# Four weight units of each expert stage loaded into buffers outside the ring

### What is the reference?

```python
def hier_moe(h, gw, gb, ew, eb, w1, w3, w2):
    gp = jax.nn.softmax((h @ gw + gb).astype(jnp.float32), axis=-1)
    g_val, g_idx = lax.top_k(gp, 1)
...
    e_val, e_idx = lax.top_k(ep, TOP_K_IN_GROUP)
...
    for gi in range(N_GROUPS):
        hid = jax.nn.silu(h @ w1[gi]) * (h @ w3[gi])
        hid = hid.reshape(B, L, EXPERTS_PER_GROUP, EXPERT_HIDDEN) * gates[:, :, gi, :, None]
        out = out + hid.reshape(B, L, GROUP_HIDDEN) @ w2[gi]
    return out
```

### What was edited?

Units 12 to 15 of the first group in each stage (the last four of w1 and w3) no longer pass through the ring, so that a stage takes 92 places in it instead of 96, and the following units move up. Units 12 and 13 go to the two halves of `hT`, once TensorE has turned the logits; units 14 and 15 go to `A_SL` (with the start of the buffers behind it) and `A_YS`, once the row table is built and the addresses are written. They have semaphores of their own. TensorE waits for these and reads the units in the same order as before; ScalarE waits for the last w1 product before the first silu of group 0. Amount of data and of arithmetic stay as they were.

```diff
--- before.py
+++ after.py
@@ -233,11 +233,25 @@
 
 
 
+AHEAD_UNITS = (12, 13, 14, 15)
+MOE_UNITS = 3 * EXPERTS - len(AHEAD_UNITS)
+
+
+def ring_place(m):
+
+    return m if m < AHEAD_UNITS[0] else m - len(AHEAD_UNITS)
+
+
+def unit_at(r):
+
+    return r if r < AHEAD_UNITS[0] else r + len(AHEAD_UNITS)
+
+
 U_GROUPS_E = (8, 12, 20, 28, 36, 44)
 U_ADA = (0, 4, 16, 24, 32, 40, 48, 52, 56, 60, 64, 68)
 U_WOUT_E = 72
 U_MOE0 = 76
-U_WIN_O = U_MOE0 + 3 * EXPERTS
+U_WIN_O = U_MOE0 + MOE_UNITS
 U_WOUT_O = U_WIN_O + 48
 U_MOE1 = U_WOUT_O + 16
 
...
+        s_ahead = [sem(f"ahead_weights_in{i}") for i in range(len(AHEAD_UNITS))]
         s_y_in, s_comb = [sem(f"expert_rows_in{t}") for t in range(4)], sem("tile_combined")
         s_first = sem("first_expert_weighted")
         s_dec_in, s_dec = sem("decay_in"), sem("decay_ready")
@@ -474,11 +489,29 @@
             if 0 <= m < 6:
                 eng.wait_ge(s_wout, m + 1)
             elif was >= U_MOE1:
-                experts_read(eng, 1, was - U_MOE1)
+                experts_read(eng, 1, unit_at(was - U_MOE1))
             elif U_MOE0 <= was < U_WIN_O:
-                experts_read(eng, 0, was - U_MOE0)
+                experts_read(eng, 0, unit_at(was - U_MOE0))
             elif was >= 0:
                 done(eng, last_reader(was))
+
+        def ahead_unit(i):
+
+            return (hT[:, 0:4, :].rearrange("p k n -> p (k n)"), hT[:, 4:8, :].rearrange("p k n -> p (k n)"),
+                    A(A_SL, UNIT), A(A_YS, UNIT))[i]
+
+        def moe_unit(layer, m):
+
+            if m in AHEAD_UNITS:
+                return ahead_unit(AHEAD_UNITS.index(m))
+            return unit((U_MOE0, U_MOE1)[layer] + ring_place(m))
+
+        def moe_arrived(eng, layer, m):
+
+            if m in AHEAD_UNITS:
+                eng.wait_ge(s_ahead[AHEAD_UNITS.index(m)], 16 * (layer + 1))
+            else:
+                arrived(eng, (U_MOE0, U_MOE1)[layer] + ring_place(m))
 
         def pack_number(layer, g, p):
 
@@ -581,22 +614,32 @@
 
                 for g in range(GROUPS):
                     for m in range(3 * PER_GROUP):
-                        n = u0 + 3 * PER_GROUP * g + m
                         if g == 0 and m in (8, 12):
 
                             for t in (range(2), range(2, 4))[m == 12] if layer == 0 else range(2) if m == 12 else ():
                                 sp.wait_ge(s_h2, 4 * layer + t + 1)
                                 sp.dma_start(h2_d[layer][t * P:(t + 1) * P, :], A(A_H2[layer] + t * D, D)
                                              ).then_inc(s_h2_out, 16)
-                        room(sp, n)
+                        ahead = g == 0 and m in AHEAD_UNITS
+                        if ahead:
+                            if m == 12:
+                                done(sp, job("logits", layer))
+                            elif m == 14:
+                                done(sp, job("table", layer))
+                                sp.wait_ge(s_addr, layer + 1)
+                            landed = s_ahead[m - 12]
+                        else:
+                            n = u0 + ring_place(3 * PER_GROUP * g + m)
+                            room(sp, n)
+                            landed = arrived_s[n % RING]
+                        to = moe_unit(layer, 3 * PER_GROUP * g + m)
                         if m < 2 * KC:
                             k, w = divmod(m, 2)
-                            sp.dma_start(unit(n), (moe_w1, moe_w3)[w][layer, g, k * P:(k + 1) * P, :]
-                                         ).then_inc(arrived_s[n % RING], 16)
+                            sp.dma_start(to, (moe_w1, moe_w3)[w][layer, g, k * P:(k + 1) * P, :]).then_inc(landed, 16)
                         else:
                             e = m - 2 * KC
-                            sp.dma_start(unit(n), moe_w2[layer, g, HIDDEN * e:HIDDEN * (e + 1), :].rearrange(
-                                "(p k) n -> p (k n)", k=2)).then_inc(arrived_s[n % RING], 16)
+                            sp.dma_start(to, moe_w2[layer, g, HIDDEN * e:HIDDEN * (e + 1), :].rearrange(
+                                "(p k) n -> p (k n)", k=2)).then_inc(landed, 16)
 
             def overflow(layer):
                 S = SLOTS[layer]
@@ -1037,6 +1080,8 @@
 
                 rows_turned(0)
                 for g in range(GROUPS):
+                    if g == 0:
+                        done(act, job("w13", layer, 0, 0, PACKS[layer] // 2 - 1))
                     for b in range(PACKS[layer] // 2):
                         n = job("w13", layer, g, 0, b)
                         done(act, n)
@@ -1472,7 +1517,7 @@
 
                 rows_turned(0)
                 for g in range(GROUPS):
-                    u0 = (U_MOE0, U_MOE1)[layer] + 3 * PER_GROUP * g
+                    m0 = 3 * PER_GROUP * g
                     for w in range(2):
                         for b in range(PACKS[layer] // 2):
                             begin(pe, job("w13", layer, g, w, b))
@@ -1481,7 +1526,7 @@
                             taken(pe, job("xt", layer, g, p, half))
                     for k in range(KC):
                         for w in range(2):
-                            arrived(pe, u0 + 2 * k + w)
+                            moe_arrived(pe, layer, m0 + 2 * k + w)
                             for p in range(PACKS[layer]):
                                 n = job("w13", layer, g, w, p // 2)
                                 c = 256 * (p % 2)
@@ -1489,7 +1534,7 @@
                                     e = per * p + i
                                     ins = pe.matmul(bank(n)[S * i:S * (i + 1), c:c + HIDDEN],
                                                     A(A_XGT + p * D + k * P + S * i, S),
-                                                    unit(u0 + 2 * k + w)[:, HIDDEN * e:HIDDEN * (e + 1)],
+                                                    moe_unit(layer, m0 + 2 * k + w)[:, HIDDEN * e:HIDDEN * (e + 1)],
                                                     start=(k == 0 and p % 2 == 0), stop=(k == KC - 1),
                                                     skip_group_check=True)
                                 if k == KC - 1 and p % 2:
@@ -1507,7 +1552,7 @@
                     for p in range(PACKS[layer]):
                         taken(pe, job("ht", layer, g, p))
                         for i in range(per):
-                            arrived(pe, u0 + 2 * KC + per * p + i)
+                            moe_arrived(pe, layer, m0 + 2 * KC + per * p + i)
                         for half in range(2):
                             n = job("w2", layer, g, p, half)
                             begin(pe, n)
@@ -1515,8 +1560,8 @@
                                 for i in range(per):
                                     ins = pe.matmul(bank(n)[S * i:S * (i + 1), :],
                                                     A(A_HIDT + p * 256 + k * P + S * i, S),
-                                                    unit(u0 + 2 * KC + per * p + i)[:, D * k + 512 * half:
-                                                                                    D * k + 512 * (half + 1)],
+                                                    moe_unit(layer, m0 + 2 * KC + per * p + i)[
+                                                        :, D * k + 512 * half:D * k + 512 * (half + 1)],
                                                     start=(k == 0), stop=(k == 1))
                             ins.then_inc(full_s[n % BANKS], 1)
```

### What does the profiler show before the change?

One profiled execution on the slowest core, in us unless ns is written; L12 is line 12 of the kernel. 1 busy time (PEld: TensorE's weight loads), 2 busy tenths in 40 slices (PEclk: granted clock), 3 DMA queues, 4 the chain that ended last, 5 costly groups with the idle time before them and its releaser, 6 DMA issues.

```text
span 1239.9 us, 14606 instructions
## 1 busy us (share of the span) xinstructions
PE 960.6 (77%) x6112; PEld 619.4 (50%) x6112; DVE 376.7 (30%) x668; ACT 289.9 (23%) x446; POOL 147.8 (12%) x164
## 2 busy tenths in 40 slices
PE   4799998889859887777358999999986656655640
PEld 2577775444447443434147887878775422212210
DVE  2642135542541010100386624242625210100003
ACT  4411224421111010100262443434511010100002
POOL 2301013100030202010113020202100100000000
PEclk9799999999979999999868999999998686767776
DMA  9937778990539999999760614242575599999973
GB/s 343 314 118 277 275 277 305 406 390 18 186 119 418 418 421 419 421 420 421 265 223 26 204 53 151 70 134 97 178 285 227 193 424 419 421 421 421 420 293 126
DMA packets 89596, 341.39 MB, mean 275 GB/s; under 512 B 10876, under 2 KB 35960, under 8 KB 63288
## 3 DMA queue, kind: packets, MB, share of 16 engines
q1 hardware_dynamic: 78024, 314.86, 64.8%
q0 software_dynamic: 11504, 25.56, 6.3%
HBM read 336.02 MB, written 16.94 MB: 285 GB/s over the span
## 4 chain that ended last, share of the span: by engine, by line
PE 54%; DMA 33%; DVE 7%; SPq 2%; ACT 2%; issue 2%; POOLq 0%; POOL 0%; DVEq 0%; ACTq 0%
PE bank L1187 39%; DMA ring<-in_moe_w_dram 30%; PE bank L1490 4%; PE bank L1516 3%; PE bank L1216 3%; PE bank L1193 3%; DMA ring<-in_ada_w_dram 1%; DMA arena<-y_d 1%; SPq L540 1%; PE bank L1350 1%; DVE stat L1712 1%; DMA arena<-h_d,gidx 1%; SPq L594 1%; ACT arena L900 1%; DMA y_d<-arena,sidx 0%
## 5 line engine op out<-in xcount | busy, mean ns | idle before, releaser
L1490 PE MATMUL bank<-ring,arena 128*64 128x256 f32 (+1 forms) x2048 | 212.2, 445 | 78.7 <-DMA ring<-in_moe_w_dram 76.6
L1490 PEld LDWEIGHTS bank<-ring,arena 128*64 128x64 f32 (+1 forms) x2048 | 109.9, 136 | 180.8 <-DMA ring<-in_moe_w_dram 126.0
L1516 PE MATMUL bank<-ring,arena 128*64 128x512 f32 (+1 forms) x512 | 103.6, 724 | 56.9 <-DMA ring<-in_moe_w_dram 56.9
L1187 PE MATMUL bank<-ring_parts,hT_parts 128*128 128x512 f32 x352 | 128.5, 395 | 3.1 <-DVE arena_parts L2163 3.1
L1187 PE MATMUL bank<-hT_parts,ring_parts 128*128 128x512 f32 (+1 forms) x288 | 107.3, 373 | 0.0
L1781 DVE TENSOR_TENSOR ring_parts<-ring,ring_parts 128x2048 fp32r<-128x2048 f32 x36 | 81.1, 2289 | 51.5 <-ACT ring_parts L923 51.5
L1187 PE MATMUL bank<-bc_gate_parts,ring_parts 128*128 128x512 f32 (+1 forms) x288 | 90.7, 383 | 7.7 <-DVE hT_parts L1772 5.2
L923 ACT ACTIVATE ring_parts<-ring 128x2048 fp32r<-128x2048 f32 x44 | 81.9, 1904 | 57.0 <-DMA ring<-in_w_in_e_dram 45.4
L1187 PE MATMUL bank<-ring_parts,arena_parts 128*128 128x512 f32 x288 | 94.5, 392 | 0.0
L2063 DVE TENSOR_TENSOR arena<-bank,arena 128x512 f32<-128x512 f32 x12 | 8.3, 692 | 281.4 <-PE bank L1490 281.4
L1516 PEld LDWEIGHTS bank<-ring,arena 128*64 128x64 f32 (+1 forms) x512 | 31.7, 143 | 123.0 <-issue 122.6
(11 more groups left out here) (203 smaller groups left out, 1046.8 us busy)
## 6 DMA issues: line engine op xcount, KB each, us to landing
ring<-in_moe_w_dram SPq DMA_DIRECT2D x192, 1024.0 KB, 26.7
ring<-in_ada_w_dram SPq DMA_DIRECT2D x48, 1024.0 KB, 15.9
ring<-in_w_in_o_dram SPq DMA_DIRECT2D x24, 1024.0 KB, 7.9
ring<-in_w_in_e_dram SPq DMA_DIRECT2D x12, 1024.0 KB, 15.5
ring<-in_w_out_o_dram SPq DMA_DIRECT2D x8, 1024.0 KB, 5.6
arena<-y_d SPq DMA_DIRECT2D x6, 1024.0 KB, 8.3
ring<-in_w_out_e_dram SPq DMA_DIRECT2D x4, 1024.0 KB, 18.0
arena<-mod_rows_d POOLq DMA_DIRECT2D x4, 1024.0 KB, 8.6
```

Of the source, the lines that this page charges most:

```text
L1187: ins = pe.matmul(where, stationary, moving, start=(start and i == 0), stop=(last and i == len(pairs) - 1))
L1490: ins = pe.matmul(bank(n)[S * i:S * (i + 1), c:c + HIDDEN], A(A_XGT + p * D + k * P + S * i, S), unit(u0 + 2 * k + w)[:, HIDDEN * e:HIDDEN ...
L1516: ins = pe.matmul(bank(n)[S * i:S * (i + 1), :], A(A_HIDT + p * 256 + k * P + S * i, S), unit(u0 + 2 * KC + per * p + i)[:, D * k + 512 * ...
```

### How long did it take before?

| | us |
|---|---|
| median of 3 runs | 1239.72 |
| lowest, highest | 1238.49, 1240.25 |
| profiled execution | 1241.57 |
| its span in the trace | 1239.9 |

### What was predicted before the run?

The weight stream was taken to bound both expert stages. Moving units 12 to 15 into idle time gains 16.4 us, side effects cost 2.5: 1239.7 - 16.4 + 2.5 = 1225.8 us; predicted 1225.5 us, range 1220.5 to 1231.5.

### What happened to the run time?

New time over old: 0.9923, so faster.

| | before | after |
|---|---|---|
| median | 1240.25 us (5 runs) | 1230.61 us (5 runs) |
| lowest, highest | 1238.49, 1242.71 | 1228.87, 1233.17 |
| profiled execution | 1241.57 us | 1229.63 us |
| its span | 1239.9 us | 1228.0 us |

The ratio is 0.9923, 95% interval [0.9904, 0.9943]: 9.6 us gained, between 7.1 and 11.9.

The account below looks back on a forecast made before the run.

Parts of the forecast that it names:

- The stage is bound by the weight stream: Both expert stages: saturated stream at 424 GB/s, 2.47 us per unit; only bytes moved into idle DMA stretches shorten a stage.
- Units 12 and 13 fall wholly into idle time: Routing in each layer: both units, released by the logits, load while nothing moves; 9.9 us gained.
- Units 14 and 15 bring another 6.5 us: Beside the row gathers: of 4.9 us each, an estimated 2.5 us in layer 0 and 4 us in layer 1.
- a delay of 1 to 3 us: Start of the first expert matmuls: gathers share bandwidth with units 14 and 15, so it comes 1 to 3 us later.
- The ring is still 12 deep behind the extra places: Layer 0: unit 28 waits until unit 16 is read, so the stream may run dry for 1 to 2 us.
- The way to a slower kernel: Both layers: first matmuls 6 us late twice, about 8 us dry at unit 28; roughly 1243 us, slower given 0.04.
- The rival that every unit outside the ring is worth the same: Theory B of the two-unit experiments: each unit outside brings an eighth of 9.6 us, about 1235.5 us; no chance given.

### Why the direction and the range held and the gain was a third smaller than forecast

The kernel gets faster because weights are moved while the DMA engines would stand idle during routing, and almost all of that comes from the first two of the four units. The other two bring next to nothing because they hold up the gathers on which the first products wait, and because in layer 0 the ring later runs dry. With only units 12 and 13 outside the ring the kernel took 0.9927 [0.9905, 0.9949] of the time before, 9.1 us less; with all four it took 0.9923 [0.9904, 0.9943], 9.6 us less. The prediction was 1225.5 us, 14 us less, in a range of 1220.5 to 1231.5; measured were 1230.61 us.

- **The stage is bound by the weight stream, and only bytes moved into idle time shorten it.** This held. In the change and four variants of it each stage became shorter by as much as the idle time of the DMA engines in its first 90 us fell, within 1.7 us; with the change that time fell from 18.8 to 16.4 us in layer 0 and the stage from 265.4 to 263.1 us.

- **Units 12 and 13 fall wholly into idle time, 9.9 us for both layers.** This held: 9.1 us measured with these two alone (8.6 by the medians). The window 340:345, empty before, moves 375 GB/s after.

- **Units 14 and 15 bring another 6.5 us, less 2.5 us for all side effects.** This is the term that was mis-sized: where 4.0 us net were forecast, the kernel with all four units gained 0.5 us more than the one with 12 and 13 alone, which the intervals don't tell from nothing. Units 14 and 15 are asked for when the addresses are known, at the same time as the gathers of the experts' rows. I read the engines' share there (0.78 in layer 0, 0.41 in layer 1) as room to be filled and estimated a delay of 1 to 3 us. In the traces the gathers take 7.8 us from issue to landing instead of 3.9, and the first w1 product comes 5.6 us later in layer 0 and 3.6 us later in layer 1. The ring's next slot is given back only when TensorE has read a unit, so the first refill comes 32.5 us after the logits instead of 26.9, and the engines stand idle behind the gathers: a share of 0.59 in 365:370. What the late loads put in at the front of layer 0 is lost again behind it: from 15 to 45 us behind the logits the engines are idle for 4.3 us with the change, and for 3.9 us with units 12 and 13 alone. With only two units outside the ring, asked for as late as 14 and 15, the kernel gained 2.5 us, 0.9980 [0.9962, 0.9999], and next to nothing in layer 0.

  When units 14 and 15 waited until the gathers had landed, and 12 and 13 stayed early, the gathers took 4.1 us again, the first w1 product came as early as before within 0.6 us, and the kernel took 0.9891 [0.9871, 0.9912], 13.5 us less than before (its interval just touches that of the change). That this is about what I had predicted for the change bears out the worth of the four places, not my reading of the gathers. And it isn't all the price of the delay: in layer 0, 2.6 of the 3.3 us of idle time that it saved against the change lie in the dry stretch in front of unit 28 (below), and only in layer 1, with a stage 2.1 us shorter, does the delay stand alone.

- The Trainium skill, page "DMA: Bandwidth & Descriptors", section "Queues, rings and completion order", says that each DMA engine takes turns between the queues that have work for it, a packet at a time. By that rule, a gather that shares the engines with another queue's stream gets a part of them and lands later, though it was issued first, and the trace agrees: the first gather left GpSimd at 352.31, SyncE's two units at 352.96, and the gathers' median time to landing doubled.

- **The ring is still 12 deep behind the extra places, so the stream may run dry for 1 to 2 us at unit 28.** The mechanism was right, the size too low. I took off 2.5 us for this and for the late first products together; measured were 2.7 us of dry stretch, and first products 5.6 and 3.6 us late. Unit 28 could be asked for only at 404.02, when unit 16 had been read; the stream dropped to 86 and 94 GB/s, 2.7 us of idle time. With the outside places given to units 22 and 23 instead of 14 and 15, the slots came back earlier, the stretch ran at 422 and 418 GB/s, and the stage of layer 0 was 3.0 us shorter, though its first product still came 29.2 us after the logits.

- The way to a slower kernel that I had named (first products 6 us late twice, 8 us dry at unit 28) came half true: they were 5.6 and 3.6 us late, but only 2.7 us were dry. It left out that the two units' bytes had been moved by then; the delay used up that gain and hardly more.

- The rival that every unit outside the ring is worth the same is ruled out: two early units gave 9.1 us, a ratio of 0.9927 [0.9905, 0.9949], where it asks for 0.9961, and two late ones gave 2.5 us.

What stays open: with the places given to units 22 and 23, layer 1 was 2.9 us shorter as well, where no dry stretch was to be removed. No run both keeps the gathers clear and gives the places to units read late, so it isn't known whether the two gains add up. The stages of the two profiled executions became shorter by 7.1 us together, and the other 2.5 of the 9.6 us are not placed. And the two profiled spans differ by 11.9 us, more than the 9.6 us of the medians, because the profiled run of before was 3.7 us late already ahead of the first load that differs.

### What carries over to other kernels?

Look for idle time of the DMA engines ahead of a stage bound by its stream, and count a load placed there as gain only as far as nothing that the stage's start waits for is in flight beside it: a share of 0.78 in a window of gathers looked like room for other loads, and with such loads beside them the gathers of layer 0 took twice as long. A prefetch that collides with such a short transfer may be better asked for a few microseconds later, when that has landed (here 9.6 us gained became 13.5 us, part of it because the ring no longer ran dry). Places beside a ring add depth only once: look in the trace at the first request that then waits for a slot, and give the places to units that are read late, so that the ring's slots come back sooner (here the stage of layer 0 was 3.0 us shorter by it).

### What did the runs show of the hardware?

With only GpSimd's transfers in flight, the gathers and the rows of the modulation, the engines reached a share of 0.78 and 217 GB/s in 360:365 of the kernel before. With two weight units beside them the share was 0.98 and 1.01 and the rate 398 and 390 GB/s. All bytes together thus went faster, and still the gathers landed 3.9 us later: the better use of the engines and the later start of TensorE come from the same overlap.
